# First weight pieces on one queue, and a new order of splits, row factors and S5 tables before the projection of q

## The chip, the core and the metric

One core of a Trainium2 chip runs the whole kernel as one program. The metric is the device time of one execution in microseconds (us). Five engines take part: PE (TensorE, matrix products), DVE (VectorE), ACT (ScalarE), POOL (GpSimd) and SP (SyncE, which here only issues DMAs). Every engine works through its own list of instructions in order, and semaphores hold one back until another has finished.

## The reference

One layer of a hybrid model on 512 tokens of width 1024. Only its first part matters here:

```
hn   = rms_norm(x, norm_mix)            # 512 x 1024
proj = hn @ w_in                        # 1024 x 2048
u, q, k, v = four blocks of 512 columns of proj
y_ssm = s5_mixer(u, ...)                # 32 groups of 16 channels, 64 complex states each
y_att = moba_attention(rms_norm(q), rms_norm(k), v, rel_bias)
h = x + concat(rms_norm(y_ssm), rms_norm(y_att)) @ w_out
h = h + memory_cross_attention(h, mem)
h = h + conv_ffn(h)
```

The S5 mixer needs, beside u, powers of a complex decay for each state (from exp, sin and cos of the parameters) and tables made from them.

## The kernel before

**Products.** Every large product is done in three passes: each operand is split into a high part (rounded to fp32r) and a low part (the rest), and PE adds high x high, high x low and low x high (`mm3`, L505 to L507). ACT writes the high part, then DVE the low part. For weights these are `split_hi` (L484) and `split_lo` (L495), in units of 128x1024 elements: unit 4 to 7 are q's weights, 8 to 11 k's, 12 to 15 v's. Two raw buffers hold a chunk of two units each; a chunk is loaded (`load_chunk`, L467) once the low parts of the chunk before it in that buffer are written. PE waits for a unit's low part before it uses it.

**The u product** comes first, with weights and activations in five pieces, listed in `PIECES` as (first slice, number of slices) over the eight 128-row slices of the inner dimension. `piece_load` brings the transposed input `xt` and the weights of a piece, `piece_hi` (ACT) and `piece_lo` (DVE) split both (an operation on `wring` for the weights, one on `xs` for each slice of the input), and `u_pass` on PE (L2016) makes 12 matmuls of 128x512 for each slice, 96 in all. The weights of piece 0 are issued by ACT's queue, all else by SP's.

**Rows' factors.** The input isn't normalised before the product; each row's factor 1/rms is applied behind it. `x_square` (ACT) sums the squares of the four row tiles `xr`, `mean_sq("x")` (DVE, L1401) makes the mean, `pow_event` and four small operations on POOL end in `xr_ready`, `token_factors` (PE, eight short matmuls of `ident` and `rs`) spreads the factors, ACT copies them to `xbc`, and `u_scale` (DVE, four operations of 128x512) applies them to ACT's copies of u's four tiles. DMAs then write u out and read it back grouped by state (`u_write`, `u_read`).

**Tables.** DVE raises the decay to powers (`pw`, eighteen small operations behind `ab_ready`) and prepares phases in four steps `turns(0..3)`; ACT takes their sines (`ph`). POOL builds `w1p_table(q)` and `ca_table(q)` for four groups q one after the other, from `xr_ready` on. PE uses them in `weights_in(q)` and `kernels_in(q)`, with `states_in(q)`, `scan(q)` on DVE and `outputs(q)` behind. These small steps are written by hand between the tiles of the q, k and v products: `proj_tile(u, ...)` is one unit against one of four row tiles, six matmuls.

**Order.** Nothing is scheduled by a program: the order on each engine is that of the code.

## Time and profile before

| | |
|---|---|
| median of 3 runs | 678.8 us (676.71 to 679.09) |
| the profiled execution, own time | 678.51 us |
| its span, first to last instruction | 676.6 us |
| PE busy | 659.1 us, 97% of the span |
| DVE busy | 487.3 us, 72% |
| ACT busy | 344.1 us, 51% |
| POOL busy | 175.3 us, 26% |
| granted TensorE clock, mean | 0.994 of full speed |

All stretches below are counted from the span's start. The profiled execution lies 1.9 us above its span and 0.3 us under the median. PE is nearly always busy, so the place to look at is the few stretches in which it isn't, and those in which it is busy at a lower clock.

### The profile page before, as it was taken

The page shows a single profiled execution, that of the slowest core. Times are in us where ns is not written, and L with a number is a line of the kernel's source. Part 1 is how long each engine was busy: PE and PEld are TensorE (multiplying, and loading weights), DVE is VectorE, ACT ScalarE, POOL GpSimd, SP SyncE. Part 2 cuts the span into 40 slices and gives each one's busy share as a digit, 9 for nine tenths or more (in the row PEclk, how much of TensorE's full clock was granted, in tenths as well). Part 3 has the DMA queues.
Part 4 walks back from the last instruction along what each step waited for, and adds up shares of the span by engine and source line. Part 5 has one row for each costly group of instructions (what it writes and reads, how often), then busy time and mean ns, then how long its engine had stood idle before and what let it go on. Part 6 is the DMA issues. An engine that isn't in the chain of part 4 may idle for free.

```text
span 676.6 us, 10577 instructions
## 1 busy us (share of the span) xinstructions
PE 659.1 (97%) x3918; PEld 543.2 (80%) x3918; DVE 487.3 (72%) x798; ACT 344.1 (51%) x592; POOL 175.3 (26%) x183
## 2 busy tenths in 40 slices
PE   6989999999999999999999999999999999999996
PEld 5767888877778788888998888888888888888885
DVE  5879999759766656556787675666656687868966
ACT  6545655766844554664454333333334345555661
POOL 3899996033221102230101111011110122000000
PEclk9997999999999999999999999999999999999999
DMA  8744874577110305030347556555565446653753
GB/s 311 290 148 146 127 194 126 139 223 250 63 64 2 117 39 187 1 125 0 125 152 251 192 188 212 186 188 185 186 221 214 156 177 222 207 194 116 207 167 125
DMA packets 67958, 108.64 MB, mean 161 GB/s; under 512 B 15843, under 2 KB 40588, under 8 KB 66380
## 3 DMA queue, kind: packets, MB, share of 16 engines
q1 hardware_dynamic: 64460, 101.51, 46.0%
q10 hardware_dynamic: 3456, 6.58, 3.1%
q8 instruction: 25, 0.41, 0.3%
q14 instruction: 17, 0.14, 0.1%
HBM read 91.16 MB, written 17.31 MB: 160 GB/s over the span
## 4 chain that ended last, share of the span: by engine, by line
PE 89%; DVE 4%; ACT 2%; DMA 2%; SPq 2%; issue 1%; POOL 0%; ACTq 0%; DVEq 0%; POOLq 0%
PE pb L505 25%; PE pb L507 25%; PE pb L506 25%; PE pb L1963 8%; PE pb L1966 5%; DVE F L1398 2%; PE pb L2016 2%; DMA raw<-in_w_in 1%; ACT F L1004 1%; SPq L665 1%; DMA F<-scr_y 1%; DVE wring L495 1%; SPq L678 0%; DVE wring L1398 0%; DVE wring L498 0%
## 5 line engine op out<-in xcount | busy, mean ns | idle before, releaser
L505 PE MATMUL pb<-xs,wring 128*128 128x512 f32 (+1 forms) x400 | 149.6, 374 | 0.0
L507 PE MATMUL pb<-xs,wring 128*128 128x512 f32 (+1 forms) x400 | 148.9, 372 | 0.0
L506 PE MATMUL pb<-xs,wring 128*128 128x512 f32 (+1 forms) x400 | 148.8, 372 | 0.0
L1404 DVE SCALAR_TENSOR_TENSOR F<-pb,cols,F 128x511 f32<-128x511 f32 x88 | 65.9, 749 | 72.1 <-ACT F L1004 70.6
L505 PE MATMUL pb<-wring,xs 128*128 128x512 f32 x240 | 99.2, 413 | 4.1 <-DVE wring L495 3.8
L495 DVE TENSOR_TENSOR wring<-raw,wring 128x1024 fp32r<-128x1024 f32 x70 | 93.1, 1332 | 10.5 <-ACT wring L484 10.3
L1004 ACT ACTIVATE F<-pb,cols 128x512 f32<-128x512 f32 x50 | 38.2, 767 | 115.7 <-PE pb L507 115.5
L507 PE MATMUL pb<-wring,xs 128*128 128x512 f32 x240 | 94.4, 393 | 0.0
L506 PE MATMUL pb<-wring,xs 128*128 128x512 f32 x240 | 94.1, 392 | 0.0
L505 PEld LDWEIGHTS pb<-xs,wring 128*128 128x128 f32 x400 | 75.3, 188 | 13.6 <-issue 0.6
L507 PEld LDWEIGHTS pb<-xs,wring 128*128 128x128 f32 x400 | 75.3, 188 | 13.2
L506 PEld LDWEIGHTS pb<-xs,wring 128*128 128x128 f32 x400 | 75.4, 188 | 12.8
L484 ACT ACTIVATE wring<-raw 128x1024 fp32r<-128x1024 f32 x74 | 77.5, 1052 | 8.2 <-DMA raw<-in_x_wkv 3.4
L505 PE MATMUL pb<-wring,bs 128*128 128x512 f32 x170 | 68.6, 404 | 0.6 <-DVE wring L1398 0.5
L814 POOL TENSOR_TENSOR F<-F 128x256 f32<-128x256 f32 x27 | 21.8, 808 | 172.7 <-DVE F L1398 171.3
L507 PE MATMUL pb<-wring,bs 128*128 128x512 f32 x170 | 66.4, 390 | 0.0
L506 PE MATMUL pb<-wring,bs 128*128 128x512 f32 x170 | 66.3, 390 | 0.0
L1004 ACT ACTIVATE F<-pb 16x128 f32<-16x128 f32 (+4 forms) x82 | 31.4, 392 | 58.9 <-PE pb L1966 40.4
L1963 PE MATMUL pb<-F 128*64 128x64 f32 (+6 forms) x1056 | 59.7, 263 | 1.1 <-DVE F L1398 0.7
L505 PEld LDWEIGHTS pb<-wring,xs 128*128 128x128 f32 x240 | 45.4, 189 | 15.3 <-DVE wring L495 4.2
L1963 PEld LDWEIGHTS pb<-F 128*64 128x64 f32 (+4 forms) x1056 | 46.2, 147 | 13.8 <-issue 10.6
L1398 DVE TENSOR_TENSOR F<-F 128x512 f32<-128x512 f32 (+1 forms) x74 | 55.6, 766 | 2.2 <-ACT F L1004 1.4
(154 smaller groups left out, 1003.6 us busy)
## 6 DMA issues: line engine op xcount, KB each, us to landing
raw<-in_ffn_w_up SPq DMA_DIRECT2D x22, 1024.0 KB, 5.4
F<-in_ffn_w_down SPq DMA_DIRECT2D x11, 1024.0 KB, 5.0
scr_w<-F SPq DMA_DIRECT2D x11, 1024.0 KB, 3.9
F<-in_x SPq DMA_DIRECT2D x8, 512.0 KB, 8.1
raw<-in_w_in ACTq DMA_DIRECT2D x4, 1024.0 KB, 6.1
raw<-in_w_out SPq DMA_DIRECT2D x4, 1024.0 KB, 4.8
raw<-scr_w SPq DMA_DIRECT2D x8, 512.0 KB, 3.8
raw<-scr_w SPq DMA_DIRECT2D x15, 256.0 KB, 4.6
```

The lines of the kernel that those rows point to most:

```text
L484: ins = nc.scalar.activation(w_unit(u, 0), raw_unit(u), ACT.Copy)
L495: ins = nc.vector.tensor_tensor(w_unit(u, 1), raw_unit(u), w_unit(u, 0).bitcast(f32), ALU.subtract)
L505: nc.tensor.matmul(ps, lh, rh, start=first, stop=False)
L506: nc.tensor.matmul(ps, lh, rl_, start=False, stop=False)
L507: return nc.tensor.matmul(ps, ll, rh, start=False, stop=last)
L814: return nc.gpsimd.tensor_tensor(o, a, b, ALU.subtract)
L1004: return nc.scalar.activation(o, i, f, **k)
L1398: return V.tensor_tensor(o, a, b, op)
L1404: return V.scalar_tensor_tensor(out=o, in0=a, scalar=s1, in1=b, op0=o1, op1=o2)
L1963: return nc.tensor.matmul(o, l, r, start=start, stop=stop)
L1966: return nc.tensor.transpose(o, i, ident[0:i.shape[0], 0:i.shape[0]])
L2016: return nc.tensor.matmul(pb[uses[f"u{m}"][0]][:, :], lh, rh, start=k == 0 and n == 0, stop=k == KD - 1 and n == 2)
```

## The change

The pieces of u become six: the piece of slices 2 and 3 is cut in two. All of them are issued on SP's queue, weights ahead of the input, and three of the four row tiles x go behind the last piece. ACT and DVE split the first four pieces one behind the other; DVE's powers stand behind piece (4, 2) and ahead of (6, 2), where they stood ahead of both. One more warming matmul of `ident` runs at PE's start. `token_factors` stands right behind u on PE, no longer between the second and third tile of unit 4. ACT splits unit 5 ahead of u's copies and unit 6 behind those of u and of the factors; DVE splits unit 6 right behind `u_scale`, ahead of `turns(2)`, `turns(3)` and the mean of the memory rows. On PE `weights_in(0)` goes behind unit 5, `kernels_in(0)` from the first tile of unit 6 to the first of unit 7, and `outputs(0)` from behind unit 7 to behind unit 8.

```diff
@@ -42,3 +42,3 @@
 
-PIECES = [(0, 1), (1, 1), (2, 2), (4, 2), (6, 2)]
+PIECES = [(0, 1), (1, 1), (2, 1), (3, 1), (4, 2), (6, 2)]
 
@@ -215,3 +215,3 @@
         piece_in = [sem(f"piece_in{i}") for i in range(len(PIECES))]
-        k0_hi, u_hi, u_lo, u_ready = sem("k0_hi"), sem("u_hi"), sem("u_lo"), sem("u_ready")
+        k_hi, u_hi, u_lo, u_ready = sem("k_hi"), sem("u_hi"), sem("u_lo"), sem("u_ready")
         x_in = [sem(f"x_in{t}") for t in range(TT)]
@@ -615,2 +615,4 @@
                 k, n = PIECES[i]
+                sync.dma_start(piece_raw(k, n).rearrange("p (k n) -> p k n", k=n), w_in[:, k:k + n, 0:DS])\
+                    .then_inc(piece_in[i], 16)
                 sync.dma_start(xt[:, k:k + n, :],
@@ -618,5 +620,2 @@
                     .then_inc(piece_in[i], 16)
-                if i > 0:
-                    sync.dma_start(piece_raw(k, n).rearrange("p (k n) -> p k n", k=n), w_in[:, k:k + n, 0:DS])\
-                        .then_inc(piece_in[i], 16)
 
@@ -625,3 +624,3 @@
 
-            for i in range(3):
+            for i in range(5):
                 piece_load(i)
@@ -629,7 +628,5 @@
             x_load(0)
-            x_load(1)
-            piece_load(3)
-            piece_load(4)
-            x_load(2)
-            x_load(3)
+            piece_load(5)
+            for t in range(1, TT):
+                x_load(t)
             load_chunk(sync, 2)
@@ -1017,3 +1014,3 @@
                 ins = A_(piece_w(0, k, n), piece_raw(k, n), ACT.Copy)
-                ins.then_inc(hi_done if i else k0_hi, 1)
+                ins.then_inc(k_hi if k + n - 1 in (0, 2) else hi_done, 1)
                 for d in range(k, k + n):
@@ -1027,6 +1024,4 @@
             act.dma_start(first[:, :], A["first"]).then_inc(par_in, 16)
-            act.dma_start(piece_raw(0, 1), w_in[:, 0, 0:DS]).then_inc(piece_in[0], 16)
             act.wait_ge(par_in, 16)
             A_(sp[:, 2, :], lam[:, 2 * GP:3 * GP], ACT.Exp).then_inc(stp_ready, 1)
-            piece_hi(0)
             act.wait_ge(sa_ready, 1)
@@ -1034,4 +1029,4 @@
             A_(sp[:, 6, :], sp[:, 3, :], ACT.Exp, scale=float(L)).then_inc(mag_ready, 1)
-            piece_hi(1)
-            piece_hi(2)
+            for i in range(4):
+                piece_hi(i)
             act.wait_ge(ang_ready, 1)
@@ -1039,8 +1034,7 @@
             A_(sp[:, 10, :], sp[:, 7, :], ACT.Sin, scale=0.5).then_inc(sin_ready, 1)
-            x_square(0)
-            x_square(1)
-            piece_hi(3)
             piece_hi(4)
-            x_square(2)
-            x_square(3)
+            x_square(0)
+            piece_hi(5)
+            for t in range(1, TT):
+                x_square(t)
             split_hi(act, U_Q)
@@ -1048,2 +1042,3 @@
             A_(cmat[:, 2], cmat[:, 0], ACT.Copy, scale=-1.0).then_inc(cneg_ready, 1)
+            split_hi(act, U_Q + 1)
             by_step = lambda a: a.rearrange("p (k i) -> p i k", i=L)
@@ -1052,4 +1047,4 @@
                 drained(A_(steps_first(uT[:, m, :]), by_step(read(act, f"u{m}")[:, :]), ACT.Copy), f"u{m}")
-            split_hi(act, U_Q + 1)
             drained(A_(steps_first(xbc), by_step(read(act, "xb")[:, :]), ACT.Copy), "xb")
+            split_hi(act, U_Q + 2)
             act.wait_ge(mem_in, 16 * MT)
@@ -1120,6 +1115,5 @@
 
-            split_hi(act, 6)
-            weights_in(0)
-            load_chunk(act, 4)
             split_hi(act, 7)
+            load_chunk(act, 4)
+            weights_in(0)
             act.wait_ge(turn_ready, 1)
@@ -1468,5 +1462,8 @@
                 k, n = PIECES[i]
-                dve.wait_ge(hi_done if i else k0_hi, max(1, i))
+                if k + n - 1 in (0, 2):
+                    dve.wait_ge(k_hi, k // 2 + 1)
+                else:
+                    dve.wait_ge(hi_done, (k + n) // 2)
                 ins = tt(piece_w(1, k, n), piece_raw(k, n), piece_w(0, k, n).bitcast(f32), ALU.subtract)
-                if i > 0:
+                if k + n - 1 not in (0, 2):
                     ins.then_inc(lo_done, 1)
@@ -1508,4 +1505,4 @@
             V.tensor_scalar_min(c(11), lam[:, 0:GP], -1e-4).then_inc(lre_ready, 1)
-            piece_lo(0)
-            piece_lo(1)
+            for i in range(4):
+                piece_lo(i)
             dve.wait_ge(lre_ready, 1)
@@ -1515,5 +1512,5 @@
             V.reciprocal(c(12), c(12)).then_inc(den_ready, 1)
-            piece_lo(2)
             dve.wait_ge(ang_ready, 1)
             turn_step()
+            piece_lo(4)
             dve.wait_ge(ab_ready, 1)
@@ -1533,4 +1530,3 @@
                     last.then_inc(pw_ready, 1)
-            piece_lo(3)
-            piece_lo(4)
+            piece_lo(5)
             dve.wait_ge(sq_done, TT)
@@ -1552,8 +1548,8 @@
                 u_scale(m)
-            dve.wait_ge(sq_done, TT + MT)
-            mean_sq("mem")
+            split_lo(dve, U_Q + 2)
             turns(2)
-            split_lo(dve, 6)
             turns(3)
-            split_lo(dve, 7)
+            dve.wait_ge(sq_done, TT + MT)
+            mean_sq("mem")
+            split_lo(dve, U_Q + 3)
 
@@ -2008,3 +2004,3 @@
 
-            for i in range(7):
+            for i in range(8):
                 mm(pb[7][:, 0:128], ident[:, :], ident[:, :])
@@ -2031,3 +2027,3 @@
                             filled(last, f"u{m}")
-                if 1 <= i < len(PIECES) - 1:
+                if k0 + n in (2, 4, 6):
                     last.then_inc(unit_used, 1)
@@ -2042,7 +2038,5 @@
 
-            for t in range(TT):
-                proj_tile(4, U_Q, "q", t)
-                if t == 1:
-                    pe.wait_ge(xr_ready, 1)
-                    token_factors("xb", "x")
+            pe.wait_ge(xr_ready, 1)
+            token_factors("xb", "x")
+            proj(4, U_Q, "q")
             pe.wait_ge(relb_in, 32)
@@ -2120,4 +2114,4 @@
 
-            weights_in(0)
             proj(5, U_Q, "q")
+            weights_in(0)
             for t in range(TT):
@@ -2126,6 +2120,8 @@
                     states_in(0)
+            for t in range(TT):
+                proj_tile(7, U_Q, "q", t)
+                if t == 0:
                     kernels_in(0)
-            proj(7, U_Q, "q")
-            outputs(0)
             proj(8, U_K, "k")
+            outputs(0)
             weights_in(1)
```

Line numbers in the changed kernel differ by a few (L1398 of before is L1392 with the change, L1404 is L1398, L1963 is L1959). What stands in DVE's list around the powers, before (`pw` and `F<-pw` are the powers, `wring` and `xs` the low parts of a piece):

```order
L1398 TENSOR_TENSOR F<-pw 128x16 x4
L1398 TENSOR_TENSOR pw<-F 128x16 x2
L1398 TENSOR_TENSOR F<-pw 128x16x2 x4
L1398 TENSOR_TENSOR pw<-F 128x16x2 x2
L1398 TENSOR_TENSOR F<-pw 128x16x4 x4
L1398 TENSOR_TENSOR pw<-F 128x16x4 x2
L1398 TENSOR_TENSOR wring<-raw,wring 128x1024
L1404 SCALAR_TENSOR_TENSOR xs<-F,first,xs 128x512 x2
L1398 TENSOR_TENSOR wring<-raw,wring 128x1024
L1404 SCALAR_TENSOR_TENSOR xs<-F,first,xs 128x512 x2
```

and with the change:

```order
L1392 TENSOR_TENSOR wring<-raw,wring 128x1024
L1398 SCALAR_TENSOR_TENSOR xs<-F,first,xs 128x512 x2
L1392 TENSOR_TENSOR F<-pw 128x16 x4
L1392 TENSOR_TENSOR pw<-F 128x16 x2
L1392 TENSOR_TENSOR F<-pw 128x16x2 x4
L1392 TENSOR_TENSOR pw<-F 128x16x2 x2
L1392 TENSOR_TENSOR F<-pw 128x16x4 x4
L1392 TENSOR_TENSOR pw<-F 128x16x4 x2
L1392 TENSOR_TENSOR wring<-raw,wring 128x1024
L1398 SCALAR_TENSOR_TENSOR xs<-F,first,xs 128x512 x2
```

A piece of two slices has come ahead of the powers, and one is left behind them.

DVE's list from the scaling of u (`F<-F 128x512 x4`) to the first operation of the scan (`pb`), before (L495 is the low part of a unit, 6 and then 7; `ms` is the mean of the memory rows, and the 128x1024 rows are `turns`):

```order
L1398 TENSOR_TENSOR F<-F 128x512 x4
L1401 TENSOR_SCALAR ms<-sq 128x2
L1404 SCALAR_TENSOR_TENSOR F<-F 128x1024
L1398 TENSOR_TENSOR F<-F 128x1024
L495 TENSOR_TENSOR wring<-raw,wring 128x1024
L1401 TENSOR_SCALAR F<-F 128x1024
L1404 SCALAR_TENSOR_TENSOR F<-F 128x1024
L495 TENSOR_TENSOR wring<-raw,wring 128x1024
L1398 TENSOR_TENSOR pb<-pb,F 128x256
```

and with the change:

```order
L1392 TENSOR_TENSOR F<-F 128x512 x4
L495 TENSOR_TENSOR wring<-raw,wring 128x1024
L1398 SCALAR_TENSOR_TENSOR F<-F 128x1024
L1392 TENSOR_TENSOR F<-F 128x1024
L1395 TENSOR_SCALAR F<-F 128x1024
L1398 SCALAR_TENSOR_TENSOR F<-F 128x1024
L1395 TENSOR_SCALAR ms<-sq 128x2
L495 TENSOR_TENSOR wring<-raw,wring 128x1024
L1392 TENSOR_TENSOR pb<-pb,F 128x256
```

Unit 6 stands right behind the scaling; the mean and the four operations of `turns(2)` and `turns(3)` stand between units 6 and 7.

PE's list where the first tile of unit 6 ends (64x64 is `states_in(0)`, 16x128 `kernels_in(0)`), before:

```order
L505 MATMUL pb<-wring,xs 128x512
L506 MATMUL pb<-wring,xs 128x512
L507 MATMUL pb<-wring,xs 128x512
L1963 MATMUL pb<-F 64x64 x16
L1963 MATMUL pb<-F 16x128 x16
L505 MATMUL pb<-wring,xs 128x512
```

and with the change, at the same place:

```order
L505 MATMUL pb<-wring,xs 128x512
L506 MATMUL pb<-wring,xs 128x512
L507 MATMUL pb<-wring,xs 128x512
L1959 MATMUL pb<-F 64x64 x16
L505 MATMUL pb<-wring,xs 128x512
L506 MATMUL pb<-wring,xs 128x512
```

`kernels_in(0)` has gone from here; it stands 24 large matmuls further on, behind the first tile of unit 7.

## Rows read from the trace of the kernel before

**Rows 1.** What PE waited for: us in total, times, longest.

```profile
PE pb L505 <- DVE wring L495: 3.8, 1, 3.8
```

**Rows 2.** PE's timeline: start us, us, engine, line, operation, count [idle before <-releaser].

```profile
8.49 13.54 PE L2016 MATMUL pb<-xs,wring 128*128 128x512 f32 x48 [3.61 <-ACT xs L1004]
23.29 11.22 PE L2016 MATMUL pb<-xs,wring 128*128 128x512 f32 x48 [1.26 <-DVE xs L1404]
34.34 0.39 PE L505 MATMUL pb<-wring,xs 128*128 128x512 f32 x1
...
37.06 1.05 PE L1963 MATMUL pb<-ident,rs 128*128 128x128 f32 x8
...
51.94 0.79 PE L505 MATMUL pb<-wring,xs 128*128 128x512 f32 x1 [3.82 <-DVE wring L495]
...
54.80 2.98 PE L1963 MATMUL pb<-F 128*64 128x64 f32 x64
...
76.26 0.66 PE L1963 MATMUL pb<-F 64*16 64x128 f32 x32
...
91.13 2.24 PE L1963 MATMUL pb<-F 128*64 128x64 f32 x96
```

**Rows 3.** PE by window: us, PE busy (instructions), granted clock, DMA share, GB/s.

```profile
51.90:54.90 3.00, 2.96 (x8) 0.50 0.57 189
```

**Rows 4.** Matmuls of u from 8.4 to 13.4 us: ns min/median/max.

```profile
L2016 PE MATMUL pb<-xs,wring x12: 479/628/792, 8.5 to 13.3; 128*128 128x512 f32 x12
```

**Rows 5.** ACT's timeline to 30 us.

```profile
3.65 0.21 ACT L1004 ACTIVATE sp<-first 128x16 f32<-128x16 f32 x1 [0.73 <-DMA first<-in_first]
7.19 0.63 ACT L1004 ACTIVATE wring<-raw 128x512 fp32r<-128x512 f32 x1 [3.32 <-DMA raw<-in_w_in]
...
10.54 1.06 ACT L1004 ACTIVATE wring<-raw 128x1024 fp32r<-128x1024 f32 x1 [0.77 <-DMA raw<-in_w_in]
...
19.19 1.06 ACT L1004 ACTIVATE wring<-raw 128x1024 fp32r<-128x1024 f32 x1 [0.27 <-DMA raw<-in_w_in]
```

**Rows 6.** DVE's timeline to 30 us.

```profile
15.79 0.57 DVE L1398 TENSOR_TENSOR F<-pw 128x16 f32<-128x16 f32 x4 [0.38 <-POOL pw L788]
...
19.41 1.76 DVE L1398 TENSOR_TENSOR wring<-raw,wring 128x1024 fp32r<-128x1024 f32 x1
21.10 2.14 DVE L1404 SCALAR_TENSOR_TENSOR xs<-F,first,xs 128x512 fp32r<-128x512 f32 x2
...
24.83 1.40 DVE L1404 SCALAR_TENSOR_TENSOR xs<-F,first,xs 128x512 fp32r<-128x512 f32 x2
26.16 0.16 DVE L1401 TENSOR_SCALAR ms<-sq 128x4 f32<-128x4 f32 x1
```

**Rows 7.** DVE's timeline from 30 to 100 us.

```profile
36.19 1.22 DVE L495 TENSOR_TENSOR wring<-raw,wring 128x1024 fp32r<-128x1024 f32 x1 [4.49 <-ACT wring L484]
38.78 6.48 DVE L1398 TENSOR_TENSOR F<-F 128x512 f32<-128x512 f32 x4 [1.37 <-ACT F L1004]
...
49.58 2.30 DVE L495 TENSOR_TENSOR wring<-raw,wring 128x1024 fp32r<-128x1024 f32 x1
...
54.50 2.08 DVE L495 TENSOR_TENSOR wring<-raw,wring 128x1024 fp32r<-128x1024 f32 x1
...
62.88 4.18 DVE L495 TENSOR_TENSOR wring<-raw,wring 128x1024 fp32r<-128x1024 f32 x2
...
89.03 0.76 DVE L1398 TENSOR_TENSOR F<-pb,F 128x256 f32<-128x256 f32 x2
```

**Rows 8.** POOL's timeline from 20 to 110 us.

```profile
31.11 0.64 POOL L788 TENSOR_TENSOR rs<-rs,rt 128x4 f32<-128x4 f32 x1
...
38.41 1.30 POOL L797 TENSOR_TENSOR F<-F 128x512 f32<-128x512 f32 x1
...
69.30 1.42 POOL L901 TENSOR_TENSOR F<-F 128x576 f32<-128x576 f32 x1
...
77.99 1.61 POOL L797 TENSOR_TENSOR F<-F 128x512 f32<-128x512 f32 x1
```

More of the change, by code:

```diff
@@ L1039, in _ @@
             A_(sp[:, 10, :], sp[:, 7, :], ACT.Sin, scale=0.5).then_inc(sin_ready, 1)
+            piece_hi(4)
             x_square(0)
-            x_square(1)
-            piece_hi(3)
-            piece_hi(4)
-            x_square(2)
-            x_square(3)
+            piece_hi(5)
+            for t in range(1, TT):
+                x_square(t)
             split_hi(act, U_Q)
@@ L1119, in gelu @@
                     .then_inc(gelu_ready, 1)
-            split_hi(act, 6)
+            split_hi(act, 7)
+            load_chunk(act, 4)
             weights_in(0)
-            load_chunk(act, 4)
-            split_hi(act, 7)
             act.wait_ge(turn_ready, 1)
@@ L1552, in _ @@
                 u_scale(m)
+            split_lo(dve, U_Q + 2)
+            turns(2)
+            turns(3)
             dve.wait_ge(sq_done, TT + MT)
             mean_sq("mem")
-            turns(2)
-            split_lo(dve, 6)
-            turns(3)
-            split_lo(dve, 7)
+            split_lo(dve, U_Q + 3)
             def m_lo(i):
@@ L2119, in head_transposes @@
                 filled(last, f"{pre}{t}")
+            proj(5, U_Q, "q")
             weights_in(0)
-            proj(5, U_Q, "q")
             for t in range(TT):
@@ L2126, in _ @@
                     states_in(0)
+            for t in range(TT):
+                proj_tile(7, U_Q, "q", t)
+                if t == 0:
                     kernels_in(0)
-            proj(7, U_Q, "q")
+            proj(8, U_K, "k")
             outputs(0)
-            proj(8, U_K, "k")
             weights_in(1)
```

## The prediction

> **What bounds the kernel now.** PE is busy for 97% of the span, so I read first what PE waited for, and the longest wait is a single one of 3.8 us behind a low part written by DVE [rows 1]. PE's timeline then shows where the losses stand, all of them in the first 60 us [rows 2]: u's matmuls begin only at 8.49, held by ACT's high parts; half of them done, PE waits 1.26 us for DVE; at 51.94 it has waited 3.82 us for unit 6. There is a loss behind that wait too. The stretch from 51.9 to 54.9 has a granted clock of 0.50, which is the 1.2 GHz level [rows 3], and its six large matmuls take 2.86 us (51.94 to 54.80) where 48 of them at full clock take 11.05 (23.29 to 34.34), 0.23 us each [rows 2]: 1.5 us lost, and up to 1.5 more of the 2.98 us of small ones if these doubled too. The first twelve matmuls of u also last 628 ns at the median where a later one lasts 390 [rows 4, 2], though PE wasn't waiting between them. So about 2 us at the start, 1.3, 3.8 and 2 to 3 us are there to be had, 9 to 10 in all.
>
> What else could set the end of this stretch? DVE and POOL. DVE works from 38.78 on nearly without a gap [rows 7], and POOL builds its tables one behind the other from the end of the row factors at 31.75 (31.11 + 0.64) [rows 8]. PE's `kernels_in(1)` runs at 76.26 [rows 2] and needs the second `ca_table`, ready at 70.72 (69.30 + 1.42) [rows 8]: 5.5 us to spare. `outputs(1)` runs at 91.13 [rows 2] and needs scan 1, ready at 89.79 (89.03 + 0.76) [rows 7]: 1.3 us. If PE gains more than these spares, the gain is cut there, except for what DVE and POOL gain themselves. That decides the size of the answer.
>
> **The change, step by step.**
>
> *Start.* Weights of piece 0 landed at 7.19 and those of slices 2 and 3 at 10.5; the last piece landed at 19.2 [rows 5]. By the order of the queue about 2,076 KiB were ahead of the second landing (itself included) and 5,404 KiB ahead of the third, so 8.65 us for 3,328 KiB, 2.66 us for each MiB. Piece 0 now waits for 540 KiB, no longer for its share of some 1,000: between 3.65, where 28 KiB of parameters had landed, and 7.19 I interpolate to 5.4. ACT's two operations and the handover took 1.30 us (7.19 to 8.49) [rows 5, 2], so u begins at 6.7 (bounds 5.0 and 8.5). The four first pieces then follow by the same rate at 10.5 or before, faster than PE, which has 2.7 us of matmuls for each slice. PE's own work on u is 13.54 + 11.05 = 24.6 us [rows 2], with the slow start as before, which gives 31.3 for its end. The eighth warming matmul runs while PE would wait.
>
> *Powers.* DVE's powers lasted from 15.79 to 19.41, 3.6 us, and the low parts of piece (4, 2) stood behind them; that is the wait at 23.29 [rows 6, 2]. Now only (6, 2) stands behind them. Piece (4, 2) has 3,100 KiB ahead and lands at 10.5 + 2.7 = 13.2; ACT and DVE need some 4 us, so 17.3; the powers end at 20.9; the last piece landed at 17.8 by its 4,892 KiB and ACT has its weights split by 18.9. Its low parts cost DVE 3.8 us where POOL works beside (19.41 to 23.24) and 3.1 where it does so less (23.16 to 26.23) [rows 6]: done at 24.0 to 24.7, say 24.8 with the gaps. PE needs 5.5 us behind that, 30.3. PE's own path is longer, so u ends at T = 31.3 (bounds 30.2 and 32.5), 3.0 before the 34.34 of now.
>
> *Row factors.* From the mean on DVE at 26.16 to 31.75 it took 5.6 us [rows 6, 8]. The mean stands right behind the last low part, so the factors are ready at 24.8 + 5.6 = 30.4. Three x tiles now land last, but the bytes of the whole queue are the same 6,428 KiB: 10.5 + 11.3 = 21.8, and three squares of some 1.25 us on ACT end by 24, in time. So PE doesn't wait at `token_factors`, though nothing covers it any more: each microsecond that the factors are behind T now costs one.
>
> *Unit 6.* The scaling began 1.7 us behind the factors (37.06 to 38.78) and took 6.5 us, the low part 2.3 [rows 2, 7]. Now: 33.0, 39.5, 41.8. PE gets to unit 6 at T + 13.8 = 45.1 (34.34 to the 48.1 at which the wait began [rows 2]). The wait of 3.8 us and the stretch at 1.2 GHz behind it go. The splits of units 5 and 6 that ACT now does around u's copies (1 us each, as the 1.06 us of a wring operation [rows 5]) lie beside PE's last matmuls of u and its first of unit 4; unit 6's is due on DVE only at 39.5, some 6 us behind the factors' copy.
>
> *Units 7 and 8.* DVE's work from the scaling to the end of unit 7's low part is the same in another order: 17.8 us (38.78 to 56.58) [rows 7], so 50.8. PE is there at 45.1 + 5.5 + 1.2 = 51.8: no wait, with 1.0 to spare. Scan 0 took 6.3 us (56.58 to 62.88) and a split of unit 8 half of 4.18 [rows 7], so unit 8 is ready at 59.2, and PE there at 57.9: a new wait of 1.3 us, because unit 8 has come nearer to scan 0 by what was the gap. `kernels_in(0)` and `outputs(0)` move together, with the same 42 large matmuls between them, so the DMAs between them have the time they had.
>
> *The second table.* POOL took 39.0 us from the factors to the second `ca_table` (31.75 to 70.72) [rows 8]. From 30.4 that is 69.4. PE's way from 34.34 to 76.26 is 41.9 us, less 3.8 and about 2.5 for the clock, so 35.6 [rows 2]: 31.3 + 35.6 + 1.3 = 68.2. PE waits 1.2 us there, and the gain at this point is 76.26 - 69.4 = 6.9.
>
> POOL's 39 us may not hold. Of its first table's 7.96 us (31.75 to 39.71) DVE stood idle for 4.49 [rows 7, 8]; the third table of the same form, made beside a busy DVE, took 8.88 (70.72 to 79.60) [rows 8]. With the change DVE is busy there. That would be 0.9 later, 70.3 and a gain of 6.0. The Trainium skill (page "SBUF — State Buffer", section "SBUF: two separate sides") gives a reason: a DVE operation with two SBUF inputs and a GpSimd operation that reads SBUF hold a shared port pair by turns, each for its whole instruction. It speaks against filling DVE's gap here: by it the sum would be 672.5, without it 671.6; the two table times above agree with it as far as they go. I take a gain of 6.5, between the two.
>
> *Scan 1.* DVE from unit 8's split to the end of scan 1: 26.9 us (62.88 to 89.79) [rows 7]; from 57.1 that is 84.0. PE is at `outputs(1)` at 91.13 - 6.5 = 84.6. It just fits. Behind that everything that PE waits for starts from PE's own steps, and PE is 97% busy, so the gain should last to the end.
>
> **Sum:** 678.5 - 6.5 = 672.0. The median of the runs lies 0.3 above the profiled execution, which I leave out.
>
> **Rivals.**
> 1. *The tables don't bind, scan 1 does.* If POOL is early, PE's gain is cut by DVE instead: 91.13 - 84.0 = 7.1, and 1 us more if DVE's scaling, whose 1.62 us for each operation is long beside POOL, is shorter: 670.4 to 671.4. For it: DVE has hardly a gap. Against: POOL's spare is the first to be used up.
> 2. *The clock falls in a new wait.* A wait of 1.26 us left it at full (the matmuls behind 23.29 keep the full pitch), one of 3.82 didn't [rows 2, 3]. My new waits of 1.3 and 1.2 are short, but 1 to 2 us more on POOL's side would make one of 2 to 3. Price: 1.5 us for six matmuls and about as much for the small ones, say 2.6, so 674.6, or 675.6 with POOL's lateness.
> 3. *It doesn't do what it says.* The wait for unit 6 comes back at unit 7, now behind both `turns`: 1.0 to spare is little. But one more microsecond there only shortens the wait at the table; DVE would have to be 5 us late in 17.8 to bring the gain under 3.4, or some DMA chain of the S5 part would have to stay where it is: 676 to 679.
> 4. *Slower.* The x tiles come too late. `token_factors` stands bare at u's end, and scaling, tables and unit 6 hang on it. If x's last tile landed at 29 and not at 22, factors would be ready at about 36, PE would wait 4.7 us, the clock would fall (2.6) and POOL's second table would come at 75: 1.2 before the old time, less 2.6, so 680; it decides from a landing at about 27 on. Against: the bytes and the rate; the last piece landed at 19.2 with three quarters of them.
>
> **How the numbers follow.** Forecast 0.58, rival 1 0.12, rival 2 0.12, rival 3 0.12, rival 4 0.06. About 0.5%, 3.4 us, is what a measurement of this kernel can tell from no change, so faster means under 675.1: the forecast, rival 1 and half of rival 2, 0.76. Same 0.18, slower 0.06. The range takes in the forecast with its bounds (a table 1 us early or 2 late), rival 1 and rival 2: 670.0 to 676.0.
>
> **What would show it.** In the profile of the changed kernel u's matmuls begin at 6.7 and the factors' eight follow at 31.3 with no idle time; the 3.8 us wait on L495 is gone and no window between 45 and 60 has a granted clock of 0.50; two waits of about 1.2 us stand before unit 8 (on DVE) and before `kernels_in(1)` (on POOL); `kernels_in(1)` is at 69.8. I'd be wrong if the u part ends after 33, if PE waits over 3 us at either, or if PE is ahead by 6 us at 90 and not at the end.

## The result and the profile after

| | before | after |
|---|---|---|
| time, median (range) | 678.56 us (676.71 to 679.09) | 672.12 us (671.54 to 672.58) |
| ratio | | 0.9909, 95% interval 0.9889 to 0.9930 |
| profiled execution, its span | 678.5, 676.6 | 671.5, 669.6 |
| end of the last matmul in it | 671.35 | 666.35 |
| span behind the last matmul | 5.25 | 3.25 |

The last matmul before, then after (start us, us; what follows is line, operation and operands):

```profile
670.96 0.39 PE L507 MATMUL pb<-wring,bs 128*128 128x512 f32 x1
```

```profile
665.96 0.39 PE L507 MATMUL pb<-wring,bs 128*128 128x512 f32 x1
```

The forecast of 672.0 was met. But the last two lines of the table show that it was met for a sum that isn't mine: TensorE (PE) gained 5.0 us where I had 6.5, and another 2.0 came from a place that the prediction doesn't name, the last output DMA. A second profiled execution of each kernel gives nearly the same split, 4.7 and 1.9. Both parts are taken apart below.

What PE waited for in the kernel after (total us, times, longest), which answers to [rows 1]:

```profile
PE pb L2012 <- ACT xs L1001: 2.0, 1, 2.0
...
PE pb L505 <- ACT pbuf L1001: 1.4, 1, 1.4
PE pb L1959 <- POOL F L898: 1.1, 1, 1.1
PE pb L1959 <- DMA F<-scr_u: 0.9, 1, 0.9
```

The wait of 3.8 us is gone. Three short ones stand in its place: at unit 8, at the second table and, not forecast, at the reads of u from scratch. The same in PE's timeline after, beside [rows 2] (u; the factors; `kernels_in(0)`; unit 8; `outputs(0)`; `kernels_in(1)`; `states_in(1)`; `outputs(1)`):

```profile
7.27 24.83 PE L2012 MATMUL pb<-xs,wring 128*128 128x512 f32 x96 [1.97 <-ACT xs L1001]
31.94 1.05 PE L1959 MATMUL pb<-ident,rs 128*128 128x128 f32 x8
...
54.04 0.65 PE L1959 MATMUL pb<-F 64*16 64x128 f32 x32
...
60.36 0.47 PE L505 MATMUL pb<-wring,xs 128*128 128x512 f32 x1 [1.37 <-ACT pbuf L1001]
...
66.01 2.24 PE L1959 MATMUL pb<-F 128*64 128x64 f32 x96
...
70.42 0.66 PE L1959 MATMUL pb<-F 64*16 64x128 f32 x32 [1.14 <-POOL F L898]
...
73.57 1.15 PE L1959 MATMUL pb<-F 128*64 128x64 f32 x32 [0.90 <-DMA F<-scr_u]
...
86.29 2.24 PE L1959 MATMUL pb<-F 128*64 128x64 f32 x96
```

u runs through without the wait that stood at 23.29. `kernels_in(1)` is 5.84 us earlier than in [rows 2] (76.26), `outputs(1)` 4.84 (91.13): the 0.90 of wait between the two is most of what was given back, and the last matmul is 5.00 earlier. In the window in which [rows 3] had a granted clock of 0.50, the kernel after has the full one (window in us, then busy us and instructions of PE, its weight loads, DVE, ACT and POOL, then the granted clock, the DMA share and GB/s):

```profile
51.90:54.90 3.00, 3.00 (x42) 1.89 (x42) 2.93 (x9) 0.30 (x2) 3.00 (x3) 1.00 0.00 0
```

The engines that PE waits for, after. ACT's timeline (parameters; weights of the last piece; the square of q's first tile), beside [rows 5]:

```profile
5.12 0.21 ACT L1001 ACTIVATE sp<-first 128x16 f32<-128x16 f32 x1 [2.67 <-DMA first<-in_first]
...
17.39 1.07 ACT L1001 ACTIVATE wring<-raw 128x1024 fp32r<-128x1024 f32 x1 [1.28 <-DMA F<-in_xt]
...
59.54 0.68 ACT L1001 ACTIVATE pbuf<-pb,rs 128x512 f32<-128x512 f32 x1
```

DVE's (part of the powers; u's last low part; the scaling; low parts of units 6, 7 and of 8 with 9; end of scan 1), beside [rows 6, 7]:

```profile
18.28 2.09 DVE L1392 TENSOR_TENSOR F<-pw 128x64 f32<-128x64 f32 x4
...
22.70 1.89 DVE L1398 SCALAR_TENSOR_TENSOR xs<-F,first,xs 128x512 fp32r<-128x512 f32 x2
...
33.66 6.03 DVE L1392 TENSOR_TENSOR F<-F 128x512 f32<-128x512 f32 x4 [1.45 <-ACT F L1001]
39.61 2.19 DVE L495 TENSOR_TENSOR wring<-raw,wring 128x1024 fp32r<-128x1024 f32 x1
...
51.19 1.21 DVE L495 TENSOR_TENSOR wring<-raw,wring 128x1024 fp32r<-128x1024 f32 x1
...
58.27 3.58 DVE L495 TENSOR_TENSOR wring<-raw,wring 128x1024 fp32r<-128x1024 f32 x2
...
83.92 0.75 DVE L1392 TENSOR_TENSOR F<-pb,F 128x256 f32<-128x256 f32 x2
```

POOL's (factors; end of its first table; end of the second `ca_table`), beside [rows 8]:

```profile
29.47 0.64 POOL L785 TENSOR_TENSOR rs<-rs,rt 128x4 f32<-128x4 f32 x1
...
37.53 1.61 POOL L794 TENSOR_TENSOR F<-F 128x512 f32<-128x512 f32 x1
...
68.91 1.46 POOL L898 TENSOR_TENSOR F<-F 128x576 f32<-128x576 f32 x1
```

And SP's timeline, of which I had read nothing (the Toeplitz rows of group 0, which are loads that `t_load(0)` issues behind `kernels_in(0)`; then the reads of u for the other groups):

```profile
57.09 5.24 SPq L662 DMA_DIRECT2D F<-F  x8
62.37 4.16 SPq L651 DMA_DIRECT2D F<-scr_u  x8
```

The same reads in the kernel before:

```profile
65.46 4.17 SPq L654 DMA_DIRECT2D F<-scr_u  x8
```

They are issued 3.1 us earlier than before, while `kernels_in(1)` on PE comes 5.8 earlier.

### The profile page after: what moved, and what is told of

Read it like the earlier page. It is cut to its first block, busy times and chain, and to the rows that moved or that the text cites. A ratio compares the mean times of both kernels' runs of the same rounds, so it can differ in the third digit from the quotient of the medians.

```text
span 669.6 us, 10584 instructions
## 1 busy us (share of the span) xinstructions
PE 657.5 (98%) x3920; PEld 542.1 (81%) x3920; DVE 488.1 (73%) x799; ACT 344.0 (51%) x593; POOL 179.2 (27%) x183
## 4 chain that ended last, share of the span: by engine, by line
PE 94%; DMA 2%; SPq 1%; ACT 1%; DVE 1%; issue 1%; ACTq 0%; POOL 0%; POOLq 0%; DVEq 0%
PE pb L505 26%; PE pb L507 26%; PE pb L506 26%; PE pb L1959 8%; PE pb L1962 5%; PE pb L2012 4%; DMA F<-scr_u 1%; SPq L662 1%; DMA first<-in_first 1%; ACT F L1001 1%; SPq L651 1%; DVE wring L498 0%; DVE F L1392 0%; ACT wring L1001 0%; ACT wring L487 0%
## 5 line engine op out<-in xcount | busy, mean ns | idle before, releaser
L1398 DVE SCALAR_TENSOR_TENSOR F<-pb,cols,F 128x511 f32<-128x511 f32 x88 | 65.9, 748 | 71.8 <-ACT F L1001 70.3
L495 DVE TENSOR_TENSOR wring<-raw,wring 128x1024 fp32r<-128x1024 f32 x70 | 92.0, 1317 | 6.2 <-ACT wring L484 6.1
L1001 ACT ACTIVATE F<-pb 16x128 f32<-16x128 f32 (+4 forms) x82 | 31.3, 393 | 61.5 <-PE pb L1962 43.5
L1959 PE MATMUL pb<-F 128*64 128x64 f32 (+6 forms) x1056 | 58.5, 256 | 3.1 <-POOL F L898 1.1
L1959 PEld LDWEIGHTS pb<-F 128*64 128x64 f32 (+4 forms) x1056 | 45.2, 143 | 15.8 <-issue 10.5
L1392 DVE TENSOR_TENSOR F<-F 128x512 f32<-128x512 f32 (+1 forms) x74 | 55.3, 763 | 2.3 <-ACT F L1001 1.4
```

Source lines behind the costliest of these rows:

```text
L495: ins = nc.vector.tensor_tensor(w_unit(u, 1), raw_unit(u), w_unit(u, 0).bitcast(f32), ALU.subtract)
L1001: return nc.scalar.activation(o, i, f, **k)
L1392: return V.tensor_tensor(o, a, b, op)
L1398: return V.scalar_tensor_tensor(out=o, in0=a, scalar=s1, in1=b, op0=o1, op1=o2)
L1959: return nc.tensor.matmul(o, l, r, start=start, stop=stop)
```

## The experiments

Each kernel is the one after with one edit, unless it says otherwise, and each ratio is to the kernel before on the same chip. The columns: how long PE worked on u, the wait and start of `kernels_in(1)`, the wait at `states_in(1)` for the reads of u, the start of `outputs(1)` and the end of the last matmul. These columns come from one profiled execution of each. The runs stand on several chips, on which the kernel before had medians of 676.8 to 678.6 us, so times from different chips can't be compared to the microsecond.

| kernel | time (range) | ratio, 95% | u | kernels_in(1) | states_in(1) | outputs(1) | last |
|---|---|---|---|---|---|---|---|
| after | 672.12 | 0.9909 | 24.83 | 1.14, 70.42 | 0.90 | 86.29 | 666.35 |
| after, again | 672.01 (670.8 to 673.0) | 0.9923 (0.9904 to 0.9942) | 23.67 | 3.25, 71.17 | none | 86.03 | 665.99 |
| piece 0's weights on ACT's queue | 671.99 (671.8 to 673.4) | 0.9911 (0.9887 to 0.9935) | 23.62 | 2.40, 70.78 | none | 85.68 | 666.73 |
| reads of u first | 672.99 (671.9 to 674.2) | 0.9918 (0.9894 to 0.9941) | 23.70 | 2.61, 70.47 | none | 88.12 | 668.99 |
| powers for memory last | 671.01 (670.8 to 673.3) | 0.9898 (0.9873 to 0.9923) | 24.83 | 0.71, 70.18 | 0.33 | 85.49 | 666.57 |
| both | 670.30 (669.5 to 671.1) | 0.9885 (0.9862 to 0.9909) | 23.60 | 1.71, 69.43 | none | 84.34 | 664.21 |
| factors as before | 672.35 (671.7 to 676.7) | 0.9943 (0.9924 to 0.9962) | with a gap | 0.62, 70.59 | 1.26 | 86.81 | 666.80 |
| unit 6's low part as before | 673.29 (672.7 to 673.9) | 0.9945 (0.9931 to 0.9958) | 23.70 | 2.08, 70.71 | none | 85.60 | 666.52 |
| powers as before | 673.36 (671.7 to 675.0) | 0.9943 (0.9925 to 0.9962) | with a gap | 0.65, 71.89 | 0.77 | 88.03 | 668.29 |
| 12 warming matmuls | 673.15 (671.0 to 673.8) | 0.9934 (0.9918 to 0.9951) | with a gap | 3.35, 71.21 | none | 87.60 | 667.58 |
| both, kernels_in(1) late | 669.87 (668.9 to 671.4) | 0.9892 (0.9871 to 0.9913) | 23.54 | none | none | 84.29 | 665.13 |
| the same, unit 8 early | 670.43 (669.0 to 670.7) | 0.9894 (0.9874 to 0.9915) | 23.65 | none | 1.09 on ACT | 83.34 | 665.25 |
| before, again | 678.68 (677.4 to 681.3) | 1.0018 (0.9999 to 1.0038) | | | | 90.41 | 670.71 |

My theory after the result: POOL's second table sets when PE goes on, whatever u does, and the reads of u take another 0.9 behind it. The rival: what counts is when u ends.

**Piece 0's weights on ACT's queue again** (the first part of the change undone for piece 0):

```diff
                 k, n = PIECES[i]
-                sync.dma_start(piece_raw(k, n).rearrange("p (k n) -> p k n", k=n), w_in[:, k:k + n, 0:DS])\
-                    .then_inc(piece_in[i], 16)
+                if i > 0:
+                    sync.dma_start(piece_raw(k, n).rearrange("p (k n) -> p k n", k=n), w_in[:, k:k + n, 0:DS])\
+                        .then_inc(piece_in[i], 16)
 ...
             act.dma_start(first[:, :], A["first"]).then_inc(par_in, 16)
+            act.dma_start(piece_raw(0, 1), w_in[:, 0, 0:DS]).then_inc(piece_in[0], 16)
```

> The changed kernel with the weights of piece 0 issued on ACT's queue again, behind the parameters. Theory: the start of u is not on the path that sets the end; the second ca_table (70.4 us in the trace with the change) and the read of u's other groups (73.6) stay where they are, since both hang on DVE's last low part and on DVE's and ACT's order, so PE loses some 1.2 us at u's first matmul and gets it back as shorter waits there: outputs(1) stays within 0.4 us of 86.3, time 671.9 to 672.6. Rival: the start counts in full, outputs(1) at 87.5, time 673.3.

u began at 7.78, half a microsecond later, and yet took 1.2 us less (23.62), so the factors' matmuls came at 31.24, earlier than in the kernel after. All of that went into the wait at the table:

```profile
PE pb L1961 <- POOL F L899: 2.4, 1, 2.4
```

The time is that of the kernel after. So an earlier end of u (by 0.7 us) doesn't show at the end, and the queue of piece 0 doesn't either; this part of the change is worth nothing as long as the table binds. A u that ends later was not tried here.

**The reads of u ahead of group 0's Toeplitz rows on SP:**

```diff
-            t_load(0)
             sync.wait_ge(su_out, 16 * (NQ - 1))
             u_read(slice(QG, G), u_in)
+            t_load(0)
```

> The changed kernel with SP's eight reads of u's other groups issued ahead of t_load(0), which waits for kernels_in(0), and no longer behind it. Theory: with the change kernels_in(0) and t_load(0) went back by 24 matmuls and took these reads with them, so that PE waits 0.9 us for them at states_in(1); that wait goes, outputs(1) at 85.4 instead of 86.3, time 671.2. Rival: the reads get in the way of a load of weights or of t_load, the time stays at 672.1 or more.

The wait at `states_in(1)` went, as expected, and nothing was gained: u had ended 1.2 us earlier, PE waited 2.61 us at the table, and a stretch followed at the lower of its two clock levels, 0.50 or 1.2 GHz. What PE waited for, and one window behind that wait:

```profile
PE pb L1959 <- POOL F L898: 2.6, 1, 2.6
```

```profile
74.00:76.00 2.00, 2.00 (x33) 1.67 (x32) 2.00 (x2) 0.89 (x1) 1.92 (x2) 0.50 0.05 6
```

From `kernels_in(1)` to `outputs(1)` it took 17.65 us, where the kernel after, less its 0.90 of wait, takes 14.97: 2.7 us, the price that my rival 2 put on it (2.6). Making PE earlier without making POOL earlier can cost. The execution profiled was the slowest of its six (674.2 us, the others 671.9 to 673.4), so its 2.7 us aren't the price of the edit.

**The powers for the memory tokens behind the second table on POOL:**

```diff
-            pow_event(EVN["mem"])
             pool.wait_ge(sq_done, TT + MT)
             w1p_table(1)
             pool.wait_ge(ph_ready, 1)
             ca_table(1)
+            pow_event(EVN["mem"])
```

> The changed kernel with POOL's power for the memory rows (1.6 us) moved from between the first ca_table and the second w1p_table to behind the second ca_table. Theory: that table comes at about 68.8 instead of 70.4, before PE is there (69.3), so the wait of 1.1 us at kernels_in(1) goes; but the read of u's other groups still ends at 73.6, so PE waits 2.0 us at states_in(1) instead of 0.9, and outputs(1) stays at 86.3, time 672.1. Rival: the table alone sets the pace, outputs(1) at 85.2, time 671.0.

The table came only 0.25 us earlier, though 1.6 us of POOL's work was moved away from in front of it: POOL began the second table 1.47 us earlier (51.49, not 52.96) and then took 18.6 us for it and not 17.4. The reads' wait fell to 0.33; together 0.8 at `outputs(1)`. Its median is 1.1 below that of the kernel after, but its last matmul is not earlier and the intervals overlap: by itself this edit can't be told from none. Why the reads landed sooner, though SP issued them at the same time, isn't shown.

**Both together:**

> The changed kernel with both: reads of u's other groups ahead of t_load(0), and POOL's power for the memory rows behind the second ca_table. Theory: both waits go, 2.0 us, until scan 1 on DVE binds, which ended at 84.7 with the change: outputs(1) at 84.3 to 84.8, time 670.4 to 670.7. Rival: the two are not independent or a third chain binds at once, outputs(1) at 85.4 or later, time 671.2 or more.

The end came as forecast: table at 69.39, no wait for the reads, `outputs(1)` at 84.34, 670.3 us. The way there didn't: the wait at the table was to go, and scan 1 to bind, but PE still waited 1.71 us at the table, having ended u earlier, and scan 1 was done at 80.78. All six of its times (669.5 to 671.1) lie below all six of the run with piece 0's weights on ACT's queue (671.8 to 673.4), on the same chip; that one has the time of the kernel after. Two waits remain between u and `outputs(1)`, as PE's timeline shows (unit 8, `kernels_in(1)`, then `outputs(1)`):

```profile
58.81 0.47 PE L505 MATMUL pb<-wring,xs 128*128 128x512 f32 x1 [1.35 <-ACT pbuf L1001]
...
69.43 0.66 PE L1959 MATMUL pb<-F 64*16 64x128 f32 x32 [1.71 <-POOL F L898]
...
84.34 2.24 PE L1959 MATMUL pb<-F 128*64 128x64 f32 x96
```

**Three parts of the change undone one at a time.** The factors' matmuls back behind two tiles of unit 4:

```diff
-            pe.wait_ge(xr_ready, 1)
-            token_factors("xb", "x")
-            proj(4, U_Q, "q")
+            for t in range(TT):
+                proj_tile(4, U_Q, "q", t)
+                if t == 1:
+                    pe.wait_ge(xr_ready, 1)
+                    token_factors("xb", "x")
```

> The changed kernel with the row factors on PE back between the second and third tile of unit 4. Theory: DVE's chain (scaling, units 6 and 7, scan 0, unit 8, scan 1) starts 2.7 us later and its spares are used up: a wait of 2.5 us at unit 7, and scan 1 ends at 87.4 instead of 84.7, so outputs(1) goes from 86.3 to about 87.4, time 673.2. Rival 1: the waits for POOL and for the DMA behind it take it all in, no change, 672.1. Rival 2: the whole 2.7 us are lost, 674.8.

Unit 7's low part then came late (a wait of 1.86 at 52.32), and `outputs(1)` 0.5 later than in the kernel after. So this part is worth about 0.5 us on PE as long as the table stays where it is. That may be too little: u ended at about 29.9 here, 0.9 to 2.1 us earlier than in the two executions of the kernel after, and covered part of the loss.

Unit 6's low part back behind the first of the two turns that now follow it:

```diff
-            split_lo(dve, U_Q + 2)
-            turns(2)
-            turns(3)
             dve.wait_ge(sq_done, TT + MT)
             mean_sq("mem")
-            split_lo(dve, U_Q + 3)
+            turns(2)
+            split_lo(dve, 6)
+            turns(3)
+            split_lo(dve, 7)
```

> The changed kernel with DVE's order of before between the scaling and scan 0: mean, turns(2), low part of unit 6, turns(3), low part of unit 7. Theory: the low part of unit 6 ends at about 47.7 instead of 41.8 where PE arrives at 45.5, a wait of 2.2 us at unit 6; DVE's sum is the same, so units 7 and 8 and scan 1 come at the same time, and the waits of 1.4, 1.1 and 0.9 us behind take it in: outputs(1) within 0.4 us of 86.3, time 672.1 to 672.5. [...]

Only 0.38 of wait at unit 6, and `outputs(1)` at 85.60, no later than in the kernel after: with the rest of the change in place this part is worth nothing on PE. Its profiled execution has 1.0 us more behind the last matmul than the kernel after (670.8 less 666.52 is 4.3, not 3.3), of which more below. The scaling ended 6.8 us earlier than before (38.47, not 45.26 [rows 7]) and PE came to the unit 3.4 earlier, so nearly all of the wait of 3.8 us that I began with had gone with the earlier scaling, and only the last 0.4 with the order behind it.

The S5 powers back ahead of piece (4, 2)'s low parts:

```diff
             turn_step()
-            piece_lo(4)
             dve.wait_ge(ab_ready, 1)
 ...
+            piece_lo(4)
             piece_lo(5)
```

> The changed kernel with DVE's powers ahead of both last pieces again. Theory: low parts of piece (4, 2) end some 5 us later, at about 21.5 instead of 16.5, where PE with its start at 7.3 is there at 20.7: a wait of 0.8 us; the last low part and so the row factors come at the same time, so T is 0.8 later at most and outputs(1) within 0.4 us of 86.3, time 672.1 to 672.5. Rival: the powers' place is what the gain at the start came from, 673.5 or more.

PE waited 2.77 us in u. My own expectation (0.4 us) was wrong: the factors came at 32.07, not 30.11, and so the second table: 71.89, `outputs(1)` 1.7 later. Of these 1.96 us, 0.7 are DVE's, whose last low part and mean came later. The other 1.26 are POOL's own operations from the mean to the factors, 6.55 us here and 5.29 in the kernel after; why isn't shown. Of the three parts this one has the largest price in the profiles, because it moves the factors and so POOL. By the times it can't be told from the one before it (673.36 and 673.29 on the same chip).

**Twelve warming matmuls in place of eight:**

```diff
-            for i in range(8):
+            for i in range(12):
                 mm(pb[7][:, 0:128], ident[:, :], ident[:, :])
```

> The changed kernel with 12 warming matmuls at PE's start instead of 8, so that PE works on from 1.5 us until about 7.2, where u begins. Theory: the first dozen matmuls of u run at full pitch (0.23 us) instead of 0.43, u ends up to 2.4 us earlier, at 29.6 to 30.2 instead of 32.1; but POOL's tables do not move, so the waits at units 8, kernels_in(1) and states_in(1) grow and outputs(1) stays within 0.5 us of 86.3: time 671.7 to 672.3. Rival 1: u is no faster (the warming is not what the pitch hangs on). Rival 2: the 2 us come through to the end, 670.

PE came to u's last low part 0.82 us too early and to the table 3.35 too early, and the clock fell again, at about 72.7, 1.5 us behind the end of that wait:

```profile
PE pb L1959 <- POOL F L898: 3.3, 1, 3.3
```

```profile
74.00:76.00 2.00, 2.00 (x33) 1.88 (x34) 2.00 (x2) 1.31 (x2) 1.84 (x3) 0.50 0.06 11
```

u's first 72 matmuls took 16.61 us here, where an estimate for the kernel after is 19.1 (24.83 less 5.7 for the last 24). That isn't shown to come from the warming: with the factors put back, and eight warming matmuls, they took the same 16.61 (first row: twelve, second: eight).

```profile
7.32 16.61 PE L2012 MATMUL pb<-xs,wring 128*128 128x512 f32 x72 [1.47 <-ACT xs L1001]
```

```profile
7.20 16.61 PE L2012 MATMUL pb<-xs,wring 128*128 128x512 f32 x72 [1.90 <-ACT xs L1001]
```

**The kernel after again, beside two more steps on the version with both edits:**

> The changed kernel itself, on the same chip as the two that follow, so that these are read beside it: 672.1, 0.991 of the kernel before, as in its first runs. If its second look shows again 1.1 us of wait on POOL's second table and 0.9 us on the reads of u, they belong to the order of the work and not to one execution. If the last output DMA waits 1.8 us again where the kernel before shows 3.8, the 2 us behind the last matmul lie with this kernel; if it waits longer, they change from one execution to the next.

The same time, but not the same waits: u took 23.67 us this time, so PE was earlier and waited 3.25 at the table instead of 1.14 and not at all for the reads. `outputs(1)` and the last matmul stand within 0.4 us of the first execution. By my own test the split into 1.1 at the table and 0.9 at the reads therefore belongs to one execution, and what the two share, to 0.3 us, is the start of `outputs(1)`. The second table came at 71.12 (69.17 + 1.95), 40.96 us behind the factors:

```profile
69.17 1.95 POOL L898 TENSOR_TENSOR F<-F 128x576 f32<-128x576 f32 x1
```

The clock stayed at 1.00 behind a wait of 3.25 us, where it fell at waits of 2.61 and 3.35 in the kernels above:

```profile
PE pb L1959 <- POOL F L898: 3.3, 1, 3.3
```

```profile
72.00:74.00 2.00, 2.00 (x28) 1.48 (x29) 2.00 (x2) 1.91 (x8) 2.00 (x2) 1.00 0.63 233
```

So the length of one wait doesn't tell these three cases apart.

`kernels_in(1)` behind unit 9's first tile and `states_in(1)`, on top of both edits:

```diff
             weights_in(1)
-            kernels_in(1)
             for t in range(TT):
                 proj_tile(9, U_K, "k", t)
                 if t == 0:
                     states_in(1)
+                    kernels_in(1)
```

> The table and the reads as in the version with both edits (reads of u first, powers for the memory tokens last), and on TensorE kernels_in(1) no longer ahead of unit 9 but behind its first tile and states_in(1). Theory A (the end is set by the wait of 1.71 us for POOL's second table, and nothing else is late): 2.5 us of matmuls that need no table stand in its place, the wait goes, outputs(1) at 82.6 to 83.2, time 668.6 to 669.2. Theory B (what follows kernels_in(1) is already tight: its Toeplitz rows land 5.4 us behind their last issue, at 82.4, and kernels_in(1) comes 0.8 later here): the wait turns up again ahead of outputs(1), which stays at 84.0 to 84.4, time 670.0 to 670.4, no change against the version with both edits.

The wait for the table is gone and `outputs(1)` is where it was, now with a wait for the Toeplitz rows. PE's timeline (unit 8; `outputs(1)`):

```profile
59.17 0.50 PE L505 MATMUL pb<-wring,xs 128*128 128x512 f32 x1 [1.52 <-DVE wring L495]
...
84.29 2.24 PE L1959 MATMUL pb<-F 128*64 128x64 f32 x96 [1.38 <-DMA F<-F]
```

SP's timeline shows the eight loads of those rows 1.2 us later than in the version with both edits, whose row is the first of these (one fence for each kernel):

```profile
72.54 5.10 SPq L662 DMA_DIRECT2D F<-F  x8
```

```profile
73.75 5.10 SPq L662 DMA_DIRECT2D F<-F  x8
```

Theory B held: what follows the table was already tight. Unit 8 made ready earlier as well:

```diff
             weights_in(0)
+            split_hi(act, 8)
             act.wait_ge(turn_ready, 1)
 ...
-            split_hi(act, 8)
-            split_hi(act, 9)
             act.wait_ge(u_ready, 4)
-            rows("q", qk)
+            rows("q", qk, (0,))
+            split_hi(act, 9)
+            rows("q", qk, (1, 2, 3))
 ...
-            scan(0)
             split_lo(dve, 8)
+            scan(0)
```

> As the one with kernels_in(1) behind states_in(1), and unit 8 made ready earlier: its high part ahead of ACT's sines, its low part ahead of scan 0, and q's first tile drained ahead of unit 9's high part. Theory A (the wait of 1.35 us at unit 8 sits on ACT's drain of the bank and DVE's low part alone): it goes; TensorE then has to wait about 0.5 for the table again; outputs(1) at 81.3 to 82.4, time 667.3 to 668.5. Theory B (the Toeplitz rows of either group bind as soon as TensorE is ahead of them): the wait moves to outputs(0) or outputs(1), the time is that of the kernel with kernels_in(1) late, within 0.4 us.

The wait at unit 8 went, as theory A said, and came back in two places, for the Toeplitz rows as theory B said, and for ACT's copy of what `weights_in(1)` made, which neither had (PE's timeline, `states_in(1)` with `kernels_in(1)`; `outputs(1)`):

```profile
69.17 1.74 PE L1960 MATMUL pb<-F 128*64 128x64 f32 x64 [1.09 <-ACT F L1001]
...
83.34 2.24 PE L1960 MATMUL pb<-F 128*64 128x64 f32 x96 [0.84 <-DMA F<-F]
```

`outputs(1)` is a microsecond earlier than with both edits, the last matmul a microsecond later: 1.1 us of that went in three short waits behind it (the longest, 0.56 us at 141.5, on ACT's release of `pbuf`, is in both of these kernels and not in the one with both edits), and the rest isn't traced. By the table, the way from `outputs(1)` to the last matmul takes between 579.9 and 581.9 us in the 14 executions, so a microsecond gained before `outputs(1)` need not be one at the end. The three versions can't be told apart by their times. The last two have medians 2.1 and 1.6 us below that of the kernel after on the same chip (672.01), so they gain, with ranges that overlap by less than a microsecond.

**The kernel before, again, for the end of its span:**

> The kernel before itself, for a second profiled execution: in the first one its last output DMA was waited for 3.8 us where nearly every other kernel here shows 1.8, and 5.25 us lay behind the last matmul instead of 3.25. Theory A (that was one late landing): 1.8 us and 3.2 to 3.3 us now, span 674.5 to 675.0, and the two kernels differ by 5 us of matmul time in a like pair of executions. Theory B (the tail belongs to the order of the kernel before): 3.8 us again, span 676.5, and 2 of the 7 us between the two spans are the change's. Time 1.000 of itself.

This was the surprise: theory B. The 2 us behind the last matmul came again, so they are not an accident of one execution. What SP waited for at the end, before (first execution), before (second) and after:

```profile
SPq L119 <- DMA out<-F: 3.8, 1, 3.8
```

```profile
SPq L119 <- DMA out<-F: 3.7, 1, 3.7
```

```profile
SPq L119 <- DMA out<-F: 1.8, 1, 1.8
```

The DMA view of the last stretch shows a difference. First the kernel before from 671.5 to its end (GB/s in 40 slices, and its queues), then the kernel after from 666.0 to its end:

```profile
GB/s 402 370 402 353 402 386 402 450 386 321 386 337 402 337 386 353 369 161 0 0 16 0 16 16 0 32 16 32 16 32 32 16 32 0 0 0 0 0 0 0
...
q8 instruction: 1, 0.02, 2.0%
```

```profile
GB/s 296 387 410 364 364 364 364 387 364 387 364 364 364 478 364 365 364 432 364 364 410 410 387 319 432 364 364 387 364 387 182 23 0 0 0 0 0 0 0 0
```

In both executions of before, a packet of the queue named "instruction" falls about 4.2 and 3.5 us from the end, among the last output rows. The rows go on at 320 to 450 GB/s to about 673.7, and then some packets trickle at 16 to 32 GB/s for another 2 us. In the kernel after, the last packet of that queue ahead of the end comes 8.8 us from it, and in the eleven others 8.6 to 10.0. One of those has a packet of another instruction queue, 1.8 us from its end (unit 6's low part as before), and it is the only one with a tail of 4.3 and not 3.2 to 3.3:

```profile
SPq L119 <- DMA out<-F: 2.8, 1, 2.8
```

```profile
q14 instruction: 1, 0.01, 0.4%
```

So in 14 executions the long tail goes with an instruction packet among the last output rows, and never without one. That the packet causes it is likely but was not tried, and why the change moved it by some 5 us isn't known.

## Why the prediction was right, step by step

The number came out right in part by luck: PE's gain was put 1.5 us too high, and the shorter tail behind the last matmul, which the prediction doesn't have, made up 2.0.

- **Start, 6.7: mis-sized by 0.6.** u began at 7.27. The parameters, 28 KiB on ACT's queue, landed at 5.12 and not at 3.65 [rows 5], because piece 0's weights now go first on SP's queue; with them back on ACT's queue the parameters landed at 3.73. ACT's exponentials wait for the parameters, and piece 0 stands behind them. I had costed the move of the piece and not what it does to the small transfer beside it. It cost nothing at the end, as PE waited for the table anyway.
- **u's end, 31.3 (30.2 to 32.5): right,** 31.94. u took 24.83, as I had it (24.6). In other executions it takes 23.6, which the wait at the table absorbs; in the second one of the kernel after it ended at 30.78.
- **Powers and last piece: right.** The last piece landed at 17.39 (17.8 forecast), the powers took 5.2 us (16.44 to 21.65) and not 3.6, and the last low part still ended at 24.59 (24.8). Undoing this part cost 1.7 us of PE time in its profile, the most of any, of which 0.7 came by DVE.
- **Row factors, 30.4: right,** 30.11 (29.47 + 0.64); PE doesn't wait for them. The x tiles' squares ended at 23.2, so rival 4 (slower) never came near. (Rival 4 gives the last piece "three quarters" of the bytes; by the prediction's own count it was 5,404 of 6,428 KiB, 84%. Nothing hangs on it.)
- **Unit 6, 41.8: right,** 39.61 + 2.19 = 41.80. The wait and the stretch at the lower clock are gone.
- **Unit 7, 50.8: late by 1.6** (52.40). PE's first matmul of it is at 52.45, so it doesn't show as a wait, but the spare of 1.0 is used up. **Unit 8, a wait of 1.3 on DVE: right in size (1.37), wrong in the engine.** The profile names ACT: PE's bank is free when ACT has squared q's first tile, at 60.22, and half of DVE's 3.58 us from 58.27 gives 60.06 for the low part. The two are late together: the run that made both earlier is the one without this wait. Which is named changes from run to run.
- **Second table, 39.0 us from the factors: mis-sized by 1.3.** It took 40.26 (30.11 to 70.37), and 40.96 in the second execution. Its first table took 9.03 (30.11 to 39.14) where it had 7.96. DVE stood idle for 5.8 us of that first table before (the prediction counts one of two gaps, 4.49; the other is the 1.37 ahead of the scaling [rows 7]), and for 1.45 in the kernel after. The Trainium skill (page "SBUF — State Buffer", section "SBUF: two separate sides") says that POOL and a DVE operation with two SBUF inputs hold a port pair by turns; the longer table agrees with it. By that sentence I had put 0.9 on it and then taken the half. All 14 executions bear the size out: the first table took 7.7 to 8.0 us where DVE was idle for 3.6 to 5.8 of it, 8.7 with 2.5, 9.0 with 1.3 to 1.5, and 9.3 to 9.4 with 0.6 or less. `kernels_in(1)` came at 70.42, forecast 69.8: 0.6 of the gain, and at 71.17 in the second execution, 1.4 of it.
- **"The DMAs between them have the time they had": the step that failed.** `kernels_in(0)` and `outputs(0)` did move together, but on SP the reads of u for the next groups stand behind the Toeplitz rows of group 0, which wait for `kernels_in(0)`. That was put 24 large matmuls further back, so the reads were issued from 62.37 to 66.53, 3.1 us earlier than before and not 6, and PE had to wait 0.90 for them at `states_in(1)`. Of a step that is moved I had followed the matmuls and not what waits on SP behind its DMA. 0.9 of the gain in this execution; in the second the table held PE until 71.17, and the reads, issued from 61.02, were in time.
- **Scan 1, 84.0: nearly right.** It ended at 84.67, 1.6 ahead of `outputs(1)`.
- **Sum.** 6.5 less 0.6 (table) less 0.9 (reads) is 5.0, which is what PE gained in the first execution. In the second pair of executions it gained 4.7 (670.71 less 665.99), with the shortfall at the table. The other 2.0 us of the profiled difference (1.9 in the second pair) are the tail, of which I had no word. So the number was right and its composition wasn't: a prediction of PE's gain alone, correctly made, would have said 673.5.
- **Rivals.** Rival 1 (scan 1 binds) and 3 (back at unit 7) didn't happen. Rival 2 didn't in the kernel after, but its mechanism and its price (2.7 us for 2.6) showed in the run with the reads first. Its condition, the length of the wait, isn't enough: the second execution of the kernel after waited 3.25 us at full clock.

## What to carry to other kernels

When a wait on the busiest engine is taken away, look for the producer that runs without a gap beside it: here POOL's chain of tables set the gain, executions in which only TensorE was earlier gained nothing, and of three parts undone the one that moved the chain's start lost the most PE time. Work put into one engine's idle time can slow the engine beside it: POOL's first table grew by 1.1 to 1.4 us when DVE's gap beside it closed. Follow a moved step through the queue of every DMA that it issues, down to what is queued behind it. And compare the end of the last matmul as well as the span: here 2 of 7 us lay behind it.

## What was not expected of the hardware

- The tail behind the last matmul was 3.2 to 3.3 us in 11 of 14 executions, 4.3 in one and 5.2 in the two of the kernel before, and goes with an instruction packet among the last output rows.
- u takes 23.6 or 24.8 us in the same program (24.83 and 23.67 in the two executions of the kernel after); in the slower one the matmuls to 14.5 us last 628 ns at the median, in the other 395. 0.63 us is what the large matmuls before took at a granted clock of 0.50, at 52.5 us, and yet the slower execution's record shows 1.00 there. In the other it shows 0.50 from 9 to 11 us and 1.00 from 12 on. In two other kernels u took 22.3 to 22.4, a short gap left out, with the first matmuls at the later pitch.
- The clock fell at waits of 2.61 and 3.35 us and not at one of 3.25.
